# Key-value-only and own-token groups of a delta pipeline taken by turns, with the depthwise taps spread over more periods

**Trace summary.** The page is one execution under the profiler, slowest core; times in us unless marked ns, Lnnn a source line. Parts: engine busy times, 40 slices in busy tenths (PEclk is TensorE's granted clock), DMA queues, the critical chain, the costliest instruction groups (busy, mean ns, idle before and its releaser), DMA issues. The chain is left out here.

```text
span 1382.4 us, 32705 instructions; the slowest of 8 cores (1373.8 to 1382.4 us)
## 1 busy us (share of the span) xinstructions
PE 1086.6 (79%) x11260; PEld 643.9 (47%) x11260; DVE 871.3 (63%) x1616; ACT 568.6 (41%) x1228; POOL 614.8 (44%) x663
## 2 busy tenths in 40 slices
PE   1677977877977798877788887888965788599994
PEld 0444544544544465444454555555653444244442
DVE  0245478778778848787866667675451355447777
ACT  0345443443443444433444445443422455233333
POOL 3033077677766724646442423425222001346653
PEclk9688997996897999999999999999988989699998
DMA  9970231231130133211122221322347848966763
GB/s 138 156 108 17 54 49 16 37 52 17 24 65 17 33 54 54 48 20 38 32 53 37 35 53 32 69 43 39 63 88 123 147 79 145 195 208 236 242 210 118
DMA packets 56064, 112.15 MB, mean 81 GB/s; under 512 B 21072, under 2 KB 35792, under 8 KB 53072
## 3 DMA queue, kind: packets, MB, share of 16 engines
q0 software_dynamic: 23712, 66.79, 29.9%
q1 hardware_dynamic: 32192, 43.28, 10.3%
HBM read 156.38 MB, written 21.07 MB: 128 GB/s over the span
## 5 line engine op out<-in xcount | busy, mean ns | idle before, releaser
L653 PE MATMUL ps<-t 128*128 128x345 bf16 (+3 forms) x2496 | 500.4, 344 | 68.2 <-DMA t<-xp 33.3
L653 PEld LDWEIGHTS ps<-t 128*128 128x128 bf16 x2496 | 234.0, 103 | 215.9 <-issue 78.3
L1093 DVE SCALAR_TENSOR_TENSOR t<-ps,t 128x342 f32<-128x342 f32 (+1 forms) x360 | 204.7, 569 | 83.2 <-ACT t L863 68.4
L1145 DVE SCALAR_TENSOR_TENSOR t<-t 128x1024 f32<-128x1024 f32 x120 | 162.6, 1355 | 4.7
L210 POOL DMA_DIRECT2D t<-w_blk x76 | 46.0, 606 | 252.4 <-PE ps L653 165.8
L1582 PE MATMUL ps<-t 128*128 128x512 bf16 x576 | 133.7, 387 | 4.2 <-DVE t L1767 3.6
L871 ACT CAST t<-t 128x128 bf16<-128x128 f32 x128 | 38.1, 298 | 209.3 <-DVE t L1017 209.1
L1269 POOL TENSOR_TENSOR t<-t 128x342 bf16<-128x342 bf16 (+1 forms) x72 | 59.4, 825 | 138.4 <-ACT t L887 135.1
L1289 POOL TENSOR_SCALAR t<-t 128x128 f32<-128x128 f32 x120 | 110.7, 922 | 13.1 <-POOL t L1291 11.4
L1017 DVE SCALAR_TENSOR_TENSOR t<-t,ps 128x128 f32<-128x128 f32 x128 | 44.1, 344 | 98.0 <-PE ps L620 97.3
L868 ACT ACTIVATE t<-ps,t 128x128 bf16<-128x128 f32 x128 | 47.0, 367 | 143.0 <-PE ps L617 143.0
(11 more groups left out here) (254 smaller groups left out, 2010.6 us busy)
## 6 DMA issues: line engine op xcount, KB each, us to landing
t<-w_blk POOLq DMA_DIRECT2D x76, 512.0 KB, 5.3
t<-xres SPq DMA_DIRECT2D x18, 512.0 KB, 5.7
t<-sdelta SPq DMA_DIRECT2D x16, 512.0 KB, 5.4
odelta_s<-t SPq DMA_DIRECT2D x16, 512.0 KB, 4.5
y<-t SPq DMA_DIRECT2D x8, 1024.0 KB, 4.8
t<-w_out POOLq DMA_DIRECT2D x3, 2048.0 KB, 28.1
t<-xo POOLq DMA_DIRECT2D x2, 2364.0 KB, 67.2
t<-ck POOLq DMA_DIRECT2D x4, 1024.0 KB, 10.7
```

What stands on the lines that cost most here:

```text
L653: ins = e.matmul(out=psb[ci % 2][:, 0:n_], lhsT=wt(w)[:, k, :], rhs=m[:, k, c0:c0 + n_], start=k == 0, stop=k == 15)
L1093: ins = e.scalar_tensor_tensor(out=av[:, 0:w], in0=bk[:, q:q + w], scalar=pv[:, PV_QW + 4 * fc + q:PV_QW + 4 * fc + q + 1], in1=av[:, 0:w] ...
L1145: o.inc(e.scalar_tensor_tensor(out=hv, in0=src, scalar=cw, in1=hv, op0=ALU.mult, op1=ALU.add))
```

**Timings so far.**

| what | value |
|---|---|
| time, median of 3 runs | 1383.24 us (1383.18 to 1383.54) |
| the profiled execution's own time | 1384.13 us |
| its span on the slowest core | 1382.4 us |
| TensorE matmul busy | 1086.6 us (79%) |
| VectorE busy | 871.3 us (63%) |
| ScalarE busy | 568.6 us (41%) |
| GpSimd busy | 614.8 us (44%) |

**Reference program.**

```
proj = x @ w_in                        # x: prompt 4 x 2048 tokens, sample 128 x 8, D = 2048
u = glu_a * sigmoid(glu_b)             # conv branch: depthwise width 31, LayerNorm, gates
hc = layer_norm(causal_dwconv(u, conv_prev, conv_w) + conv_b)
out_conv = silu(hc) * silu(conv_gate)
q, k, v = split(silu(causal_dwconv(qkv, qkv_prev, qkv_conv_w)))   # width 4; 8 heads x 128
# gated delta rule, chunks of 64:
#   S_t = a_t S_{t-1} + k_t u_t^T,  u_t = beta_t (v_t - a_t S_{t-1}^T k_t),  o_t = S_t^T q_t
out_dn = rms_norm(o) * delta_norm_w * silu(dn_gate)
out_mem = softmax(mq @ mem_k^T) @ mem_v * silu(mem_gate)
h = concat(out_conv, out_dn, out_mem) @ w_out
y = layer_norm(ALPHA * x + h, ln_g, ln_b)
```

**Modification.** The sixteen groups are taken in the order P0 P1 O0 P2 O1 P3 .. P7 O6 O7 (P: key-value only, O: own tokens, the digit is the head). The weight ring, the semaphore counts and the buffers follow from that order. The gate chunks of own groups (`x` = 3) are set into chosen periods. Conv blocks start at slots 62, 124, 220 and 316, and their taps are spread over periods 1 to 14 by a table. The states of all eight heads become three (`Sf`) and two (`Sb`) that turn round, and a head's first tile has no product with the zero state. Rows of decay factors are loaded a group at a time. The mixed outputs of five delta heads move to a tile of their own, `dn5`, and the second stage's tiles are re-laid, some into the tail of `region`.

```diff
+    HEAD, OWN = {16: 0}, {16: True}
+    for n, g in enumerate(["P0", "P1"] + [x + str(h + y) for h in range(6) for x, y in (("O", 0), ("P", 2))] + ["O6", "O7"]):
+        HEAD[n], OWN[n] = int(g[1]), g[0] == "O"
...
+    CHUNKS = {}
+    for b in range(-2, 14):
+        CHUNKS[b] = taken(b + 2, 2, 0, 1) if OWN[b + 2] else taken(b + 2, 0, 1)
+    for b, n in ((1, 2), (2, 4), (5, 6), (6, 8), (9, 10)):
+        CHUNKS[b] += taken(n, 3)
+    CHUNKS[12] = taken(12, 3) + CHUNKS[12]
+    CHUNKS[13] += taken(16, 0)
+    CHUNKS[14] = taken(14, 3) + taken(15, 3) + taken(16, 1, 2)
+    CHUNKS[15] = taken(16, 3) + [(17, x, 0) for x in range(8)]
...
-    for n in range(17):
-        CHUNKS.append([(n, x, j) for x in range(2 if n < 8 else 4) for j in range(3)])
-    CHUNKS.append([(17, x, 0) for x in range(8)])
...
-        C0 = [62 + 47 * c for c in range(4)]
+        C0 = [62, slot(3, 4), slot(7, 4), slot(11, 4)]
+        TAPS = [[(1, 9, 16), (2, 0, 8), (3, 0, 7)], [(4, 0, 5), (5, 0, 15), (6, 0, 5), (7, 0, 6)],
+                [(8, 0, 5), (9, 0, 15), (10, 0, 5), (11, 0, 6)], [(12, 0, 5), (13, 0, 13), (14, 0, 13)]]
...
-            n_tap = 34 if c < 3 else 55
-            for i in range(n_tap):
-                taps = list(range(31 * i // n_tap, 31 * (i + 1) // n_tap))
-                C_TAP[C0[c] + 19 + i] = (c, taps, taps)
+            q = 0
+            for b, j0, n_tap in TAPS[c]:
+                n_slot = (10 if c < 3 and b == TAPS[c][-1][0] else 24) - j0
+                for i in range(n_slot):
+                    n = n_tap * (i + 1) // n_slot - n_tap * i // n_slot
+                    if n:
+                        C_TAP[slot(b, j0 + i)] = (c, list(range(q, q + n)))
+                    q += n
...
-        Sf = sb(dl2, [128, 8, 128])
-        Sb = sb(dl2, [128, 8, 128], BF)
-        rows = sb(dl2, [128, 2, 8, 128], BF)
+        Sf = sb(dl2, [128, 3, 128])
+        Sb = sb(dl2, [128, 2, 128], BF)
+        rows = sb(dl2, [128, 8, 128], BF)
...
-                            e.scalar_tensor_tensor(out=rbf[:], in0=psb[2][:, 0:128], scalar=nee[:, i, h:h + 1], in1=kv[n % 2][:, t, 1, :], op0=ALU.mult, op1=ALU.add).then_inc(s_rb, 1)
+                            if first_tile(n, t):
+                                if n:
+                                    e.wait_ge(s_um, bt_no(n, t) - 1)
+                                e.tensor_copy(out=rbf[:], in_=kv[n % 2][:, t, 1, :]).then_inc(s_rb, 1)
+                            else:
+                                e.wait_ge(s_kq, kq_no(n, t))
+                                e.scalar_tensor_tensor(out=rbf[:], in0=psb[2][:, 0:128], scalar=nee[:, i, h:h + 1], in1=kv[n % 2][:, t, 1, :], op0=ALU.mult, op1=ALU.add).then_inc(s_rb, 1)
...
+                                if jj == 0 and c and x:
+
+                                    e.wait_ge(s_mx, pair_no(max(q for q in range(16) if OWN[q] and slot(q, 23) < C0[c]), 3))
...
-            ar = sb(ph, [128, 19640])
+            ar = sb(ph, [128, 16824])
+            rt = region[:, TAIL:TAIL + 5760].bitcast(F32)
```

More of the change, by code:

```diff
@@ L90, in build_nc @@
     odelta_s = dout("odelta_s", [8, 128, 16, 128])
+    HEAD, OWN = {16: 0}, {16: True}
+    for n, g in enumerate(["P0", "P1"] + [x + str(h + y) for h in range(6) for x, y in (("O", 0), ("P", 2))] + ["O6", "O7"]):
+        HEAD[n], OWN[n] = int(g[1]), g[0] == "O"
+    AT = {(HEAD[n], OWN[n]): n for n in range(16)}
+    OI = {n: sum(OWN[q] for q in range(n)) for n in range(17)}
     W_AT = {}
     for n in range(16):
-        for x in range(2 if n < 8 else 4):
-            W_AT["P", n, x] = len(W_AT)
+        for x in range(4 if OWN[n] else 2):
+            W_AT["P", n, x] = 16 + 4 * HEAD[n] + x if OWN[n] else 2 * HEAD[n] + x
     for c in range(4):
@@ L102, in build_nc, with taken, weight_of @@
             W_AT["M", h, x] = 60 + 4 * h + x
-    RING = [[] for _ in range(4)]
[L106 to L114, removed]
+    def taken(n, *xs):
+        return [(n, x, j) for x in xs for j in range(3)]
+    CHUNKS = {}
[7 more added lines that the diff above has]
+    CHUNKS[15] = taken(16, 3) + [(17, x, 0) for x in range(8)]
+    def weight_of(c):
+        return ("M", c[1] // 2, c[1] % 2) if c[0] == 17 else ("P", c[0], c[1])
+    RING = [[] for _ in range(4)]
+    GLU_IN = {0: 0, 3: 1, 7: 2, 11: 3}
+    turn, held = [0, 1, 2, 3], ()
+    for b in range(-2, 16):
+        if b in GLU_IN:
+            held = turn[-2:]
+            for x, i in zip((1, 0), held):
+                RING[i].append(("C", GLU_IN[b], x))
+            turn = turn[:2]
+        for c in CHUNKS[b]:
+            if c[0] < 17 and c[2] == 0:
+                i = turn.pop(0)
+                turn.append(i)
+                RING[i].append(weight_of(c))
+        if b in GLU_IN and b or b == 1:
+            turn = turn + list(held)
     for x0 in (0, 2):
@@ L132, in count_pj @@
             WEND[w] = n
-    CHUNKS = []
-    for n in range(17):
-        CHUNKS.append([(n, x, j) for x in range(2 if n < 8 else 4) for j in range(3)])
-    CHUNKS.append([(17, x, 0) for x in range(8)])
-    for n in range(18):
-        for (_, x, j) in CHUNKS[n]:
-            count_pj((n, x, j), None, ("P", n, x) if n < 17 else ("M", x // 2, x % 2))
+    for b in range(-2, 16):
+        for c in CHUNKS[b]:
+            count_pj(c, None, weight_of(c))
     for c in range(4):
@@ L271, in build_nc @@
         kT = [sb(dl2, [128, 1024], BF) for _ in range(3)]
-        qT = [sb(dl2, [128, 1024], BF) for _ in range(3)]
+        qT = [sb(dl2, [128, 1024], BF) for _ in range(2)]
         vT = [sb(dl2, [128, 1024], BF) for _ in range(2)]
-        accs = sb(dl2, [128, 940])
-        acc = [accs[:, 470 * i:470 * i + 470] for i in range(2)]
+        accs = sb(dl2, [128, 684])
+        acc = [accs[:, 342 * i:342 * i + 342] for i in range(2)]
         kvst = [accs[:, 256 * i:256 * i + 256] for i in range(2)]
-        mT = region[:, 12 * NM:12 * NM + 4096].rearrange("p (k n) -> p k n", n=256)
+        mT = region[:, TAIL:TAIL + 4096].rearrange("p (k n) -> p k n", n=256)
         s_mT, s_kvd = sem("s_mT"), sem("s_kvd")
@@ L306, in build_nc @@
         utap = sb(dl2, [128, 16, 8])
-        usamp = region[:, 16 * NP:16 * NP + 1216].bitcast(F32).rearrange("p (s l) -> p s l", l=38)
+        usamp = region[:, 16 * NM - 1216:16 * NM].bitcast(F32).rearrange("p (s l) -> p s l", l=38)
         s_sg, s_glu, s_ctap, s_up, s_un, s_chist, s_old = (sem("s_c" + x) for x in ("sg", "glu", "tap", "up", "un", "hist", "old"))
-        s_rows0, s_rows, s_rows2, s_rowsS = sem("s_rows0"), sem("s_rows"), sem("s_rows2"), sem("s_rowsS")
+        s_rows = [sem("s_rows%d" % i) for i in range(4)]
         s_hist = [sem("s_hist%d" % i) for i in range(2)]
@@ L319, in build_nc @@
         s_ts, s_os, s_so, s_me, s_rm, s_on, s_oT, s_mx = (sem("s_o" + x) for x in ("ts", "os", "so", "me", "rm", "on", "oT", "mx"))
-        s_odp = sem("s_odp")
+        s_odp = [sem("s_odp%d" % i) for i in range(3)]
         def tok(arr, n):
@@ L379, in a_step @@
             n = b + 1
-            if 0 <= n <= 16 and j in A_AT and not (n < 8 and A_AT[j] == "Aq"):
+            if 0 <= n <= 16 and j in A_AT and not (not OWN[n] and A_AT[j] == "Aq"):
                 return n, A_AT[j]
@@ L392, in build_nc @@
         P_MM, P_END = {}, {}
-        for n in range(18):
-            m = 16 * len(CHUNKS[n])
+        for b in range(-2, 16):
+            m = 16 * len(CHUNKS[b])
             for j in range(24):
@@ L397, in build_nc @@
                 for q in range(m * j // 24, m * (j + 1) // 24):
-                    if not todo or todo[-1][0] != CHUNKS[n][q // 16]:
-                        todo.append([CHUNKS[n][q // 16], q % 16, q % 16])
+                    if not todo or todo[-1][0] != CHUNKS[b][q // 16]:
+                        todo.append([CHUNKS[b][q // 16], q % 16, q % 16])
                     todo[-1][2] = q % 16
-                P_MM[n - 2, j] = todo
-                P_END[n - 2, j] = [c for c, k0, k1 in todo if k1 == 15]
+                P_MM[b, j] = todo
+                P_END[b, j] = [c for c, k0, k1 in todo if k1 == 15]
         CI, CONVN, OWNS = {}, {}, {}
         CONV_AT, OWN_AT = {}, {}
-        for n in range(18):
-            for c in CHUNKS[n]:
+        for b in range(-2, 16):
+            for c in CHUNKS[b]:
                 CI[c] = len(CI)
-                if c[1] < 3 and n < 16:
+                if c[1] < 3 and c[0] < 16:
                     CONVN[c] = len(CONVN) + 1
                     CONV_AT[CONVN[c]] = c
-                    if n >= 8 and c[2] == 2:
+                    if OWN[c[0]] and c[2] == 2:
                         OWNS[c] = len(OWNS) + 1
@@ L420, in build_nc @@
         SQR = {}
[L421 to L424, removed]
+        for c in CONVN:
+            if c[1] == 0 or c[1] == 2:
+                SQR[c] = len(SQR) + 1
         def kind_of(c):
@@ L432, in chunk_cols @@
             n, x, j = c
-            if n < 8:
+            if n < 16 and not OWN[n]:
                 return xP, 342 * j, [345, 345, 343][j]
```

(112 more changed lines are left out.)

166 lines of the change are left out of this document (73 added, 93 removed).

**Predicted.** No single engine bounds the pipeline throughout: VectorE's taps fill the key-value half, TensorE is busiest in the own half. Thirteen periods give back 59 us, periods 0 and 1 cost 9 each, the last 5: net about 36 less, 1347 us, range 1318 to 1372.

**Outcome.** Run time stayed within half a per cent, up by 0.39%.

The kernel after takes 1388.92 us (median of 11 runs, 1385.54 to 1392.58) against 1383.24 us before. The ratio is 1.0039 with a 95% interval of 1.0026 to 1.0052, so it is slower by some 5 us. The forecast was 1347 us.

What follows compares the result with a forecast made beforehand.

Steps and rivals of the forecast that it cites:

- The failed step: Periods 2 to 14: 774 us before; after, eight at 56.2 and five lighter at an estimated 53, 715 us; gives back 59.
- The paces before: Scan before the change: 61.6 us a period with early ones about 145 matmuls, then 56.2 us with late ones 192.
- What bounds the two halves: Delta pipeline: taps fill VectorE in the key-value half (39 to 42 of 50 us), TensorE is busy 40 to 42 in the own half.
- The early periods: Periods 0 and 1 now hold about 190 matmuls each instead of 145: an estimated 9 us more each.
- The last period and the output stage: Last period takes three more chunks, 5 us; the output stage after it only has memory re-laid, counted zero.
- The way to the other side: Own periods: taps queued before normalisation lengthen TensorE's transpose waits; 62 us in all thirteen periods, about 1438 us; slower 0.09.

**Why the prediction was wrong.**

The forecast was 1347 us and the kernel took 1388.9 us against 1383.2. The main cause is that the depthwise taps are not hidden by spreading them, and the forecast's sum left their cost out of the periods that they were moved to. With 116 of the taps left out the kernel took 1309.8 us in the old order and 1310.8 us in the new one, so the taps cost 73 us crowded together and 78 us spread out, and the new arrangement without them gained nothing. (A period is the time in which one group's eight tiles are scanned; an own period scans a group of the core's own tokens, the others a key-value-only group.)

- **The failed step.** The sum took 774 us for periods 2 to 14 before, taps included, and "eight at 56.2 and five lighter ones at an estimated 53, 715 us" after. The 56.2 us had been read where no tap stood, and the 5 to 15 taps in each of these periods got no price. The periods took 768 us: 60.0 us on the mean of the eight with 192 matmuls and 57.7 us on that of the five with 144. Without taps the same periods took 702 us, 55.4 and 51.8 us on the mean, close to the 56.2 and 53 (in part by luck: the single ones ran from 48.5 to 60.7 us, by whether they scan an own group and how many matmuls they hold, and the 56.2 had been pulled down by the last period without taps, 50.5 us where its neighbours took 59). The term that the sum put at nothing, the taps in their new places, measured 66 us.
- **The paces before.** 61.6 us a period was taken for the first half as one kind. It held two. Periods 2 to 5, with 128 to 160 matmuls and 14 to 18 taps, took 51.6 to 57.2 us. Periods 6 to 9, with 8 to 16 taps beside 192 to 261 matmuls, took 63.8 to 72.0 us. The forecast put 17 to 22 taps into the crowded periods and about 145 matmuls into the early ones; by the code it was 8 to 18 taps, and two of these periods had 219 and 261 matmuls. The total for periods 2 to 14 before came out right all the same, 774 us forecast and 777 measured.
- **What bounds the two halves.** The forecast read the first half as filled by VectorE and the other as TensorE's, from busy shares of about 0.8, and expected mixing them to hide one behind the other. A tap keeps VectorE 1.36 us and GpSimd 1.6 us, and cost the kernel 0.63 us when they were left out of the old order. 48 matmuls fewer shorten an own period without taps by about 6 us, where they keep TensorE about 9 us (927 of them took 172.2 us between 700 and 980 us before). So half of a tap and a third of a matmul already hid behind other work. That little more could be hidden by mixing is argued from this; that nothing more was hidden is what the runs show. By the lengths of single periods with and without taps, a tap cost 0.55 us before and 0.52 us after in the key-value-only periods, and 0.98 and 0.84 us in the own ones, where the change put 42 of the 116 in place of 20.
- **The early periods.** Periods 0 and 1 got 48 matmuls more each, and period 1 three taps more, and took 11.6 us more together, where 18 were forecast. This was a size only.
- **The last period and the output stage.** Three more chunks in the last period were priced at 5 us. From its start to its last tile it took 43.3 us after against 46.2 us before, and from there to the end 339.8 against 337.4 us, so in sum they cost nothing. From the last memory projection on, the re-laid second stage takes 335.9 us against 334.9, so counting zero for it was right within 1 us. In the profiled executions the four stretches (11.6 us more, 8.6 less, 2.9 less, 2.4 more) make the mean span of the cores 2.6 us longer and that of the slowest core 3.4 us; where the other 2 us of the difference of the medians lie, these two executions don't show.
- **The way to the other side.** The forecast named taps queued in front of the own groups' normalisation, on which TensorE's transposes of their output wait, and put the time at 1438 us if it came so. The wait did grow, from 38 to 61 us, and about half of the growth is there without taps: 28 us in the old order and 40 in the new one. With the transposes one slot later, the new order took 1362.6 us, 26 us less, and the old order took 1366.2 us, 16 us less. So this wait costs both orders, and the new one some 10 us more. But taking 33 taps out of the own periods cut the wait by 13 us and left the time at 1385.1 us, because a tap was worth as much, 1.0 us, in the crowded periods that took it in. The 5 us by which the kernel came out slower are a balance of terms of 2 to 12 us, not this path alone.

The page "Perfetto Trace Analysis" of the Trainium skill, section "Optimization Strategy", says that a kernel whose most-contended engine changes over time may be improved by interleaving those regimes. This change is such an interleaving. Here it did not pay: the runs show a ratio of 1.0039, and 1310.8 against 1309.8 us without taps. The same section's other advice, to find the gaps on the engine and what releases them, agrees with the runs: the gap that VectorE's step at the transposes ended was worth 26 and 16 us.

What stays open: why a tap lengthens a period by 0.5 to 1.0 us where no engine is full. All engines walk one table of slots in program order with many waits in a slot, and that would do it, but no run changed this coupling except at the transposes. GpSimd is a rival that no run sets apart: it takes every tap too, for its own columns, and the two instructions of one keep it longer than VectorE's one:

```profile
L1289 POOL TENSOR_SCALAR t<-t 128x128 f32<-128x128 f32 x120 | 110.7, 922 | 13.1 <-POOL t L1291 11.4
L1291 POOL TENSOR_TENSOR t<-t 128x128 f32<-128x128 f32 x120 | 81.0, 675 | 18.1 <-POOL t L1289 0.4
```

The runs without taps left out both engines' part. Nor is it settled whether the new order is the faster one once the transposes are late: 1362.6 against 1366.2 us, with intervals that overlap. In their profiled executions periods 2 to 14 then took 744 us in the new order and 763 us in the old one, a lead of 18 us where it was 9 us, against which stand the 12 us of periods 0 and 1.

**What to carry to other kernels.**

When work is moved from one stage to another, price it in its new place too. A pace read from a stretch that does not hold the work is the price of the stage without it; here that left 66 us out of the sum. Find what a piece costs in a loaded stage and in a loose one by the lengths of single periods, and by a run with the piece left out, and not by a mean over a stretch or by a busy share: the own periods, which looked the looser ones, took 0.8 to 1.0 us for a tap, and the key-value-only ones 0.5 us on the mean and 1.0 us for the last ones put in. Slack in front of one in-order wait was worth more than the whole re-ordering: letting the transposes come a slot later, two or three lines, took 16 to 26 us.

**What the runs showed of the hardware.**

The tap over 1024 columns is the same instruction on the same sizes, yet it took from 1267 to 2480 ns before, with a median of 1283 ns, and from 1270 to 3107 ns after, with a median of 1284 ns:

```profile
L1145 DVE SCALAR_TENSOR_TENSOR t<-t x120: 1267/1283/2480, 186.8 to 678.3; 128x1024 f32<-128x1024 f32 x120
```

```profile
L1214 DVE SCALAR_TENSOR_TENSOR t<-t x120: 1270/1284/3107, 198.7 to 998.3; 128x1024 f32<-128x1024 f32 x120
```

Sorted by whether a GpSimd tensor instruction was running when the tap began, the mean is 1.28 us for the 34 where none was and 1.38 us for the other 86 before, 1.29 and 1.41 us after. The page "SBUF — State Buffer" of the Trainium skill, section "Who interferes with whom", says that a VectorE instruction with two SBUF inputs contends with a GpSimd instruction that reads SBUF. The tap has two SBUF inputs, and these means agree with it; no run took the GpSimd work away by itself.

TensorE's granted clock was 0.98 and 1.00 in the two periods of the old order without taps that are shown above, 0.91 and 0.90 in the two of the new order, and 0.84 in the period with 24 taps, where TensorE is busy 45.7 of 64.9 us and waits in between. So the clock does not follow the taps alone. The mean over the span was 0.909 to 0.921 on the eight cores before and 0.912 to 0.922 after, so the evener load gave nothing back there either.
